# Moving three quarters of the low-part subtractions of a two-term fp32 matmul kernel from VectorE to GpSimd

## The chip, the cores and the metric

The kernel runs on one core of a Trainium2 chip. The metric is device time in microseconds of the whole program, median of 3 runs. A core has five engines, each with an instruction queue of its own that is worked in order: TensorE (PE in the profile), VectorE (DVE), ScalarE (ACT), GpSimd (POOL) and SyncE (SP, which here only issues DMAs). They wait for one another through semaphores.

## The reference

One layer of a decoder trunk for one sequence of 256 tokens, width 2048, in fp32:

```python
mod = silu(c) @ w_ada + b_ada                 # 2048 x 12288; sh1, sc1, g1, sh2, sc2, g2
h = rms_norm(x, norm1_w) * (1 + sc1) + sh1
proj = h @ w_in                               # 2048 x 7168: aq ak av | hq hf hi hg
y = concat(dilated_window_attention(rope(aq), rope(ak), av), hgrn2(hq, hf, hi, hg)) @ w_out
x = x + g1 * y
h = rms_norm(x, norm2_w) * (1 + sc2) + sh2
u = causal_depthwise_conv(h @ w_up)           # 2048 x 11264
x = x + g2 * ((silu(u[:5632]) * u[5632:]) @ w_down)
out = rms_norm(x, final_norm_w)
```

Attention has 8 heads of 128 with three dilated windows, HGRN2 is a gated linear recurrence with 8 heads of 128.

## The kernel before

**Units.** Every weight matrix is read once, in units of 256 rows by 512 columns (512 KB, one DMA, 128 partitions by 1024 elements in SBUF). Units have one running number v. Units 0 to 111 are w_in, in 14 groups of eight (groups 0 to 13, in the order hq, hf, hi, hq, hf, hi, aq, ak, av, aq, ak, av, hg, hg); units 112 to 143 are w_out, in four groups; then come w_up and w_down. Constants in the code: OUT0 = 112, UP0 = 144.

**Two terms.** Products are made from fp32 split into a high part in fp32r and a low part. For each unit ScalarE copies `wraw` to `whi` (the high part, L521), and then the low part is `wlo = wraw - whi`, a subtraction with two inputs in SBUF. TensorE then multiplies high by high, high by low and low by high. `wraw`, `whi` and `wlo` are rings of four slots, slot v % 4.

**Who waits for whom.** SP loads unit v once the low part of unit v - 4 is done (`lo_done`). ScalarE makes the high part of v once its load has landed and TensorE has finished unit v - 4. The low part needs the high part and the same TensorE unit. TensorE starts unit v once its low part is done. So after TensorE has finished unit s, both parts of unit v = s + 4 are made, and they are needed when TensorE has gone through the three units s + 1 to s + 3. All four queues are written out as a loop over s = 0 to 143, and at each step s other work is hung in behind the split of unit s + 4:

- On DVE, at most steps up to 127, one piece of the modulation product (L1138): `acc += araw * csilu`, 128 by 1024 elements, `araw` a 512 KB block of w_ada from a ring of four.
- On DVE, from step 24 on every eighth step, one HGRN head: levels of products over 256 elements (L1165 to L1167, L1184, L1185) at four steps, and 16 predicated copies out of PSUM (L1194). TensorE forms the scores from them three and seven units after the head's first step (L786, L788, L800).
- From step 72 on, attention heads: maxima, sums and products on DVE (L1207 to L1225), scores and transposes on TensorE (L837, L843).
- On POOL, little: the start values of the accumulators (memsets and DMAs), and four times `rope`, three `tensor_tensor` on 32 partitions by 1024 elements (L464 to L466), at steps 58, 66, 82 and 90. ScalarE swaps the rows for a rope by DMA and waits for the rope before.

`on_pool(v)` says whether POOL or DVE makes the low part of unit v, up to unit 147. Both loops exist: in POOL's,

```python
if on_pool(v):
    slot = v % RING
    gp.wait_ge(s_hi, v + 1)
    gp.wait_ge(s_pe, s + 1)
    gp.tensor_tensor(wlo[:, slot], wraw[:, slot], whi[:, slot].bitcast(F32), ALU.subtract).then_inc(s_lop, 1)
```

and in DVE's the same through `lo_part` (L1129). TensorE and SP wait for `s_lop` or `s_lo` by a table of counts, `LO_COUNT`, built from `on_pool`; the later phases subtract `POOL_LO` from their unit numbers. In the kernel before `on_pool` is always false, so DVE makes all low parts.

Of the kernel before, what the change touches and what calls it, by code (L numbers as in the profile page):

```python
# [42 lines left out]
OUT0, UP0 = PROJ_UNITS, PROJ_UNITS + 32  # L43
# [30 lines left out]

def on_pool(v):

    return False


LO_COUNT = []  # L80
for _v in range(UP0 + 4):
    LO_COUNT.append(1 + sum(on_pool(w) == on_pool(_v) for w in range(_v)))
POOL_LO = sum(on_pool(w) for w in range(UP0 + 4))


# [74 lines left out]
def build(nc, x, c, positions, w_ada, b_ada, norm1_w, w_in, lb_logits, gnorm_w, w_out,  # L160
# [6 lines left out]
    with ExitStack() as ctx:  # L167
# [175 lines left out]
        def lo_done(eng, v):  # L343

            eng.wait_ge(s_lop if on_pool(v) else s_lo, LO_COUNT[v])
# [1108 lines left out]
```

## Time and profile before

| | |
|---|---|
| time of the whole program, median of 3 runs | 1405.55 us (1405.3 to 1417.64) |
| the profiled execution: its own time | 1405.55 us |
| its span, first to last instruction | 1403.5 us |
| mean granted TensorE clock | 0.953 |
| PE, DVE, ACT, POOL busy in the span | 1239.0, 1068.4, 568.2, 57.2 us |
| the steps that the change touches (129 to 633 us) | about 504 us of the span |

The profiled execution's own time is the median, and 2.05 us of it lie outside the span. DVE's instructions overlap at their ends, so that one 1.23 us subtraction takes 1.15 us of DVE's time from start to start; "busy" counts overlapping time once. A busy PE is not PE at its peak, since the ends of matmuls are modelled.

### The profile page before, as it was taken

What the parts mean: (1) busy time and instruction counts of PE and PEld (TensorE: products, weight loads), DVE (VectorE), ACT (ScalarE), POOL (GpSimd) and SP (SyncE); (2) the same over time, 40 slices, a digit from 0 to 9 for tenths busy, and PEclk for the clock granted to TensorE, in tenths of its full rate; (3) what the DMA queues carried; (4) which work ended last, traced back from release to release, by engine and by line L of the source; (5) the groups of instructions that cost most, each with busy time, mean ns of one, the idle gap of its engine ahead of it and who ended that gap; (6) DMA issues with size and microseconds to landing.
All of it is one profiled execution on the core that took longest, in us unless ns stands there. A gap on an engine that the chain in (4) does not pass through costs nothing.

```text
span 1403.5 us, 20210 instructions
## 1 busy us (share of the span) xinstructions
PE 1239.0 (88%) x7005; PEld 1088.8 (78%) x7005; DVE 1068.4 (76%) x1433; ACT 568.2 (40%) x653; POOL 57.2 (4%) x51
## 2 busy tenths in 40 slices
PE   0118999998888999995999999999999999999995
PEld 0118999897778787884888888888888888888884
DVE  5987889798888989956788878888887766545543
ACT  2104434333233445434444444444444444333332
POOL 3000000002110200000000000000000000000000
PEclk9658999999998999998999999999999999999998
DMA  9894987765565688962877676776665575555551
GB/s 379 349 384 166 397 306 246 245 234 198 178 217 168 213 296 293 344 211 78 305 236 239 231 239 230 245 240 227 209 194 185 189 251 199 194 195 195 195 194 76
DMA packets 136831, 328.75 MB, mean 234 GB/s; under 512 B 9797, under 2 KB 10038, under 8 KB 131778
## 3 DMA queue, kind: packets, MB, share of 16 engines
q1 hardware_dynamic: 134592, 316.71, 64.8%
q0 software_dynamic: 1376, 8.52, 1.6%
q10 hardware_dynamic: 802, 2.72, 0.6%
q8 instruction: 37, 0.61, 0.2%
q14 instruction: 24, 0.20, 0.0%
HBM read 323.19 MB, written 4.19 MB: 233 GB/s over the span
## 4 chain that ended last, share of the span: by engine, by line
PE 80%; DVE 11%; DMA 3%; issue 3%; ACT 2%; DVEq 0%; ACTq 0%; SPq 0%
PE bank L964 23%; PE bank L966 12%; PE bank L987 6%; PE bank L989 6%; PE bank L988 6%; PE bank L761 4%; PE bank L775 4%; PE bank L763 4%; PE bank L777 4%; PE bank L764 4%; PE bank L776 4%; DMA astart<-in_w_ada 3%; DVE wlo L1129 2%; DVE acc L1061 2%; ACT whi L521 1%
## 5 line engine op out<-in xcount | busy, mean ns | idle before, releaser
L1129 DVE TENSOR_TENSOR wlo<-wraw,whi 128x1024 fp32r<-128x1024 f32 x404 | 497.5, 1233 | 278.4 <-ACT whi L521 276.2
L521 ACT ACTIVATE whi<-wraw 128x1024 fp32r<-128x1024 f32 x408 | 431.9, 1060 | 682.0 <-PE bank L966 243.7
L964 PE MATMUL bank<-h,whi 128*128 128x512 f32 x1408 | 490.2, 392 | 2.4 <-DVE wlo L1129 2.3
L966 PE MATMUL bank<-h,wlo 128*128 128x256 f32 x1408 | 394.9, 280 | 0.0
L964 PEld LDWEIGHTS bank<-h,whi 128*128 128x128 f32 x1408 | 264.0, 188 | 61.0 <-DVE wlo L1129 2.7
L966 PEld LDWEIGHTS bank<-h,wlo 128*128 128x128 f32 x1408 | 266.8, 190 | 0.0
L761 PE MATMUL bank<-h,whi 128*128 128x256 f32 x512 | 150.9, 295 | 4.9 <-DVE wlo L1129 4.4
L763 PE MATMUL bank<-h,whi 128*128 128x256 f32 x512 | 148.3, 290 | 0.0
L764 PE MATMUL bank<-h,wlo 128*128 128x256 f32 x512 | 147.9, 289 | 0.0
L987 PE MATMUL bank<-whi,act_hi 128*128 128x512 f32 x352 | 137.0, 389 | 0.3 <-DVE evt L1328 0.3
L989 PE MATMUL bank<-whi,act_lo 128*128 128x512 f32 x352 | 136.9, 389 | 0.0
L988 PE MATMUL bank<-wlo,act_hi 128*128 128x512 f32 x352 | 136.9, 389 | 0.0
L1138 DVE SCALAR_TENSOR_TENSOR acc<-araw,small,acc 128x1024 f32<-128x1024 f32 x96 | 126.2, 1314 | 0.5
L761 PEld LDWEIGHTS bank<-h,whi 128*128 128x128 f32 x512 | 101.8, 199 | 5.4 <-DVE wlo L1129 4.6
L763 PEld LDWEIGHTS bank<-h,whi 128*128 128x128 f32 x512 | 101.8, 199 | 0.2
L764 PEld LDWEIGHTS bank<-h,wlo 128*128 128x128 f32 x512 | 101.7, 199 | 0.0
L775 PE MATMUL bank<-whi,h 128*128 128x512 f32 x192 | 78.8, 410 | 0.0
L987 PEld LDWEIGHTS bank<-whi,act_hi 128*128 128x128 f32 x352 | 66.1, 188 | 14.7 <-issue 1.1
L989 PEld LDWEIGHTS bank<-whi,act_lo 128*128 128x128 f32 x352 | 66.1, 188 | 13.8
L988 PEld LDWEIGHTS bank<-wlo,act_hi 128*128 128x128 f32 x352 | 66.1, 188 | 13.6
L777 PE MATMUL bank<-whi,h 128*128 128x512 f32 x192 | 76.2, 397 | 0.0
L776 PE MATMUL bank<-wlo,h 128*128 128x512 f32 x192 | 75.9, 395 | 0.0
(200 smaller groups left out, 1247.7 us busy)
## 6 DMA issues: line engine op xcount, KB each, us to landing
wraw<-in_w_up SPq DMA_DIRECT2D x176, 512.0 KB, 3.5
araw<-in_w_ada SPq DMA_DIRECT2D x128, 512.0 KB, 5.1
wraw<-in_w_in SPq DMA_DIRECT2D x112, 512.0 KB, 4.0
wraw<-in_w_down SPq DMA_DIRECT2D x88, 512.0 KB, 3.5
astart<-in_w_ada SPq DMA_DIRECT2D x32, 1024.0 KB, 7.3
wraw<-in_w_out SPq DMA_DIRECT2D x32, 512.0 KB, 5.1
x<-in_x ACTq DMA_DIRECT2D x1, 2048.0 KB, 18.4
x<-in_x POOLq DMA_DIRECT2D x1, 2048.0 KB, 11.5
```

The source lines that it names most:

```text
L521: act.activation(whi[:, slot], wraw[:, slot], ACT.Copy).then_inc(s_hi, 1)
L761: pe.matmul(out, whi[:, slot, k, cols], h[:, kk, 0, :], start=(kk == 0 and f % 2 == 0), stop=False, skip_group_check=True)
L763: pe.matmul(out, whi[:, slot, k, cols], h[:, kk, 1, :], start=False, stop=False, skip_group_check=True)
L764: last = pe.matmul(out, wlo[:, slot, k, cols], h[:, kk, 0, :], start=False, stop=(kk == KT - 1), skip_group_check=True)
L775: pe.matmul(out, hi(kk, tok), whi[:, slot, k, :], start=first, stop=False)
L777: last = pe.matmul(out, lo(kk, tok), whi[:, slot, k, :], start=False, stop=end)
L964: pe.matmul(out, whi[:, slot, k, cols], h[:, kk].rearrange("p a t -> p (a t)"), start=(kk == 0), stop=False, skip_group_check=True)
L966: last = pe.matmul(out[:, 0:SEQ], wlo[:, slot, k, cols], h[:, kk, 0, :], start=False, stop=(kk == KT - 1), skip_group_check=True)
L987: pe.matmul(ps[bank0 + b], hi(kk, b), whi[:, slot, k, :], start=first, stop=False)
L988: pe.matmul(ps[bank0 + b], hi(kk, b), wlo[:, slot, k, :], start=False, stop=False)
L989: last = pe.matmul(ps[bank0 + b], lo(kk, b), whi[:, slot, k, :], start=False, stop=end)
L1129: dve.tensor_tensor(wlo[:, slot], wraw[:, slot], whi[:, slot].bitcast(F32), ALU.subtract).then_inc(s_lo, 1)
```

## The change

`on_pool` becomes true for 91 of the units 4 to 139. In the w_in units those with v % 8 of 0, 1, 3, 4, 5 and 7, but not the ones with v % 8 = 4 in groups 7, 8, 10 and 11; in the w_out units the odd ones up to 139. DVE keeps 53 of the units up to 143 and all later ones. Nothing else is changed; the semaphore counts follow from the table.

```diff
 def on_pool(v):
 
-    return False
+    if v < 4 or v >= UP0 - 4:
+        return False
+    if v >= OUT0:
+        return v % 2 == 1
+    return v % 8 not in (2, 6) and not (v // 8 in (7, 8, 10, 11) and v % 8 == 4)
```

Lines from here on stand four higher in the changed kernel (L1129 becomes L1133, L464 becomes L468).

GpSimd's queue, around the first two ropes (steps 58 and 66). `rsw` holds the swapped rows, `sinr` and `cosr` the tables, `acc` the accumulator. Before:

```order
L439 DMA acc<-in_b_ada 1x16x64
L464 ISA
L464 TENSOR_TENSOR rsw<-rsw,sinr 32x1024
L465 TENSOR_TENSOR proj<-proj,cosr 32x1024
L466 TENSOR_TENSOR proj<-proj,rsw 32x1024
L464 TENSOR_TENSOR rsw<-rsw,sinr 32x1024
```

and in the changed kernel:

```order
L443 DMA acc<-in_b_ada 1x16x64
L478 TENSOR_TENSOR wlo<-wraw,whi 128x1024 x9
L468 TENSOR_TENSOR rsw<-rsw,sinr 32x1024
L469 TENSOR_TENSOR proj<-proj,cosr 32x1024
L470 TENSOR_TENSOR proj<-proj,rsw 32x1024
L478 TENSOR_TENSOR wlo<-wraw,whi 128x1024 x5
```

Low parts now stand ahead of and behind each rope in the same queue.

VectorE's queue, in the HGRN head that starts at step 72, from the piece of its first step to the first softmax maximum. Before:

```order
L1138 SCALAR_TENSOR_TENSOR acc<-araw,small,acc 128x1024
L1129 TENSOR_TENSOR wlo<-wraw,whi 128x1024
L1165 TENSOR_TENSOR tot<-tot 128x32x2
L1166 TENSOR_TENSOR qp<-qp,tot 128x256
L1167 TENSOR_TENSOR ks<-ks,tot 128x256
L1165 TENSOR_TENSOR tot<-tot 128x16x2
L1166 TENSOR_TENSOR qp<-qp,tot 128x256
L1167 TENSOR_TENSOR ks<-ks,tot 128x256
L1207 TENSOR_TENSOR smask<-bank,tab 128x384
L1208 TENSOR_REDUCE small<-smask 128x1
```

and in the changed kernel:

```order
L1142 SCALAR_TENSOR_TENSOR acc<-araw,small,acc 128x1024
L1169 TENSOR_TENSOR tot<-tot 128x32x2
L1170 TENSOR_TENSOR qp<-qp,tot 128x256
L1171 TENSOR_TENSOR ks<-ks,tot 128x256
L1169 TENSOR_TENSOR tot<-tot 128x16x2
L1170 TENSOR_TENSOR qp<-qp,tot 128x256
L1171 TENSOR_TENSOR ks<-ks,tot 128x256
L1211 TENSOR_TENSOR smask<-bank,tab 128x384
L1212 TENSOR_REDUCE small<-smask 128x1
```

The low part between the piece and the levels is gone, and with it the wait for ScalarE and TensorE that it held there; what is left on DVE is in its old order.

## Rows read from the trace of the kernel before

**Rows 1.** Page, part 1: busy time and share of the span, by engine.
```profile
PE 1239.0 (88%) x7005; PEld 1088.8 (78%) x7005; DVE 1068.4 (76%) x1433; ACT 568.2 (40%) x653; POOL 57.2 (4%) x51
```
**Rows 2.** Windows: length, PE, PEld, DVE, ACT, POOL busy, clock, DMA share, GB/s.
```profile
129.00:145.00 16.00, 14.36 (x107) 14.36 (x108) 13.09 (x11) 7.17 (x8) 0.00 (x0) 0.89 0.85 315
145.00:191.60 46.60, 46.60 (x305) 42.78 (x305) 38.72 (x33) 21.41 (x23) 1.44 (x2) 1.00 1.01 381
191.60:303.30 111.70, 109.74 (x821) 104.80 (x820) 98.62 (x197) 45.57 (x66) 1.44 (x2) 0.98 0.71 240
303.30:536.50 233.20, 203.95 (x1256) 184.09 (x1254) 203.42 (x346) 91.01 (x141) 35.51 (x16) 0.93 0.64 216
536.50:590.70 54.20, 52.50 (x235) 42.46 (x236) 51.42 (x61) 23.51 (x28) 0.73 (x1) 1.00 0.96 358
590.70:632.50 41.80, 41.74 (x181) 33.54 (x179) 23.53 (x24) 16.15 (x17) 2.31 (x2) 1.00 0.60 202
```
**Rows 3.** Waits of DVE, 145 to 592 us: total, times, longest.
```profile
DVE wlo L1129 <- ACT whi L521: 49.5, 44, 4.3
```
**Rows 4.** Waits of PE, same stretch.
```profile
PE bank L786 <- DVE ks L1167: 12.6, 2, 6.4
PE bank L837 <- DVE mlo_a L1225: 9.6, 2, 9.2
PE bank L843 <- DVE prob L1221: 7.0, 5, 2.6
```
**Rows 5.** POOL's timeline: start, duration, line, operation.
```profile
313.68 3.42 POOL L464 TENSOR_TENSOR rsw<-rsw,sinr 32x1024 f32<-32x1024 f32 x1 [54.44 <-DMA rsw<-proj]
317.06 3.31 POOL L465 TENSOR_TENSOR proj<-proj,cosr 32x1024 f32<-32x1024 f32 x1
...
417.39 2.34 POOL L464 TENSOR_TENSOR rsw<-rsw,sinr 32x1024 f32<-32x1024 f32 x1 [50.68 <-DMA rsw<-proj]
419.70 2.37 POOL L465 TENSOR_TENSOR proj<-proj,cosr 32x1024 f32<-32x1024 f32 x1
...
463.24 3.24 POOL L466 TENSOR_TENSOR proj<-proj,rsw 32x1024 f32<-32x1024 f32 x1
```
**Rows 6.** DVE's timeline beside those rows.
```profile
313.55 1.29 DVE L1138 SCALAR_TENSOR_TENSOR acc<-araw,small,acc 128x1024 f32<-128x1024 f32 x1
314.75 3.43 DVE L1129 TENSOR_TENSOR wlo<-wraw,whi 128x1024 fp32r<-128x1024 f32 x1
318.10 2.40 DVE L1165 TENSOR_TENSOR tot<-tot 128x64 f32<-128x64 f32 x1
...
416.34 1.68 DVE L1194 COPY_PREDICATED amat<-lvm,bank 128x128 f32<-128x128 uint8 x8
...
464.17 0.41 DVE L1225 TENSOR_TENSOR mlo_a<-bank,mhi_a 128x256 fp32r<-128x256 f32 x1
```
**Rows 7.** DVE's timeline in group 1, undisturbed.
```profile
145.10 1.23 DVE L1129 TENSOR_TENSOR wlo<-wraw,whi 128x1024 fp32r<-128x1024 f32 x1 [0.46 <-ACT whi L521]
146.25 1.28 DVE L1138 SCALAR_TENSOR_TENSOR acc<-araw,small,acc 128x1024 f32<-128x1024 f32 x1
```
**Rows 8.** Predicated copies (L1194) alone in two windows: length, DVE busy.
```profile
191.60:303.30 111.70, 11.74 (x56) 0.98 0.71 240
303.30:536.50 233.20, 15.11 (x72) 0.93 0.64 216
```
**Rows 9.** DVE groups by shape, 120 to 650 us.
```profile
L1252 DVE TENSOR_TENSOR ytmp<-bank,g1b 128x512 f32<-128x512 f32 x8 | 5.5, 688 | 0.1
...
L1207 DVE TENSOR_TENSOR smask<-bank,tab 128x384 f32<-128x384 f32 x8 | 4.4, 550 | 0.1
...
L1225 DVE TENSOR_TENSOR mlo_a<-bank,mhi_a 128x256 fp32r<-128x256 f32 x8 | 3.3, 417 | 0.0
...
L1218 DVE TENSOR_REDUCE small<-prob 128x1 f32<-128x256 f32 x8 | 3.3, 410 | 0.0
L1209 DVE TENSOR_REDUCE small<-smask 128x1 f32<-128x256 f32 x8 | 3.3, 409 | 0.0
```

## The prediction

> **What bounds the kernel now.** I read the page first: PE is busy for 88% of the span, DVE for 76% and POOL for 4% [rows 1]. Taken alone that invites moving work to the idle engine. But the change touches only the steps between 129 and 633 us, so I read the windows of those steps next [rows 2], cut at the ends of groups. In groups 1 and 2 (145 to 191.6) PE is busy all the time and sets the pace. In groups 3 to 6 (to 303.3) it still misses only 2 us. In groups 7 to 13 (303.3 to 536.5) it is busy for 203.95 of 233.20 us, at a granted clock of 0.93, while DVE is busy for 203.42: here DVE is what is late. The waits of PE name it: levels of the HGRN heads, the softmax, and what stands behind them in DVE's queue [rows 4]. DVE for its part stands idle for 49.5 us, all of it ahead of a low part whose high part isn't made yet [rows 3]: in each step DVE first waits for TensorE and ScalarE and then has too much to do. In the first two w_out groups (536.5 to 590.7) DVE is busy for 51.4 of 54.2 us. In the last window it has 18 us to spare.
>
> **What the change does to DVE.** It takes 91 subtractions of DVE's 144 up to unit 143. One takes 1.15 us from start to start [rows 7]. If POOL worked beside DVE without touching it, that would be 105 us less on DVE. The rows of rope say that it doesn't. A POOL `tensor_tensor` of 1024 elements with two SBUF inputs takes 2.34 to 2.37 us when DVE leaves it alone, at 417 and 419 us [rows 5]. At 313.68 such an operation starts while DVE is in a piece that ends at 314.84, and it takes 3.42 us: it waited 1.1 us. DVE's next subtraction, issued at 314.75, takes 3.43 us in place of 1.23: it ends at 318.18, about 1.1 us after the POOL operation's end at 317.10. The next POOL operation takes 3.31, the next DVE one (a product of 64 elements) 2.40 [rows 5, 6]. So two-input operations of the two engines run one after the other, in turns, and the later one stands still. Not every DVE operation is held: eight predicated copies out of PSUM take 1.68 us at 416.34 with a POOL operation starting inside them at 417.39 and taking its bare 2.34, and a subtraction with one input in PSUM takes 0.41 at 464.17, inside POOL's row of 463.24 [rows 5, 6].
>
> The Trainium skill says the same as a rule (SBUF — State Buffer, "Who interferes with whom"): a DVE instruction with two SBUF inputs contends with a GpSimd instruction that reads SBUF, as an exclusive lock, and one with at most one SBUF input outside the two-port modes doesn't. By these rows the trace agrees, 3.43 against 0.41 us. By the rule the sum is the forecast's; had the lock not held, it would be that of rival A.
>
> So each moved subtraction gives DVE 1.15 us back and holds the shared way for about 2.35: **+1.20 us** of work that must be done in turn, less what POOL does while DVE is in an operation that isn't held. The price of a 128-partition subtraction on POOL is in no row; rope's are on 32 partitions. From below I bound it by rope's 2.34, from above by the 3.42 that rope takes with its wait in it; I take 2.35, since the number of elements in a row is the same.
>
> **The sum**, window by window: DVE's busy time [rows 2], plus 1.20 us for each moved subtraction whose step lies there, less half of the time in operations that aren't held (POOL is at work about half the time), plus a quarter of DVE's former idle time. The quarter is a choice: the low parts that stay still wait for ScalarE, but two of eight and not eight of eight.
> - Groups 1 and 2, 12 moved: 38.72 + 14.4 = 53.1 against 46.6, **+6.5**. No operations that aren't held.
> - Groups 3 to 6, 24 moved: 98.62 + 28.8 = 127.4; less 5.9, half of the copies' 11.74 [rows 8]; plus 3.3 (13.1 idle) = 124.8 against 111.7, **+13.1**.
> - Groups 7 to 13, 37 moved: 203.42 + 44.4 = 247.8; less 14.7, half of 15.11 [rows 8] and of 14.3 in reductions and operations on PSUM (4.4, 3.3, 3.3, 3.3) [rows 9]; plus 7.4 (29.8 idle) = 240.6 against 233.2, **+7.4**. It is less per step than before since DVE was the bound here already, and rope's blocking is in the old figure.
> - w_out groups 0 and 1, 8 moved: 51.42 + 9.6 = 61.0, less 1.0 (three of L1252 at 0.69 [rows 9], halved), plus 0.7 = 60.7 against 54.2, **+6.5**.
> - The last window, 4 moved: 23.53 + 4.8 = 28.3 of 41.8, hidden under PE's 41.7. **0**; if the lag of the window before weren't worked off at its start, it would show there as waits of PE.
> - Group 0, 6 moved: 13.09 + 7.2 = 20.3 against 16.0, +4.3. Against it stands slack that is used up once: a low part is due three units after its slot came free, 8.7 us at the 2.9 us a unit of groups 1 and 2 (46.6 over 16), and by now it is done some 2.3 us after (1.06 for the high part, 1.23 for itself), so DVE may fall 6.4 us behind before PE notices. Together **-2.1**.
>
> Sum +31.4 us, on the profiled execution's 1405.55 us, which is also the median: **1437 us**, 2.2% slower.
>
> **What I cost at nothing.** PE and SP now wait for two semaphores in turn, by the same number of waits. Behind a waiting POOL instruction stand the rest of its low parts, four ropes and the start values of accumulators. A rope of three operations in turns with DVE takes some 10 us, and the low part behind it (unit 63, for instance) is due 8.7 us after its slot came free. Unit 62 stays on DVE, so the one behind rope has a step more; if that isn't enough, PE waits 1 to 3 us at four places, which the bounds hold. SP loads unit v after the low part of v - 4, now some 2 us later. The load has 8.7 us less 2.3, and lands in about 4; where DMAs are busy all the time (share 1.01 in groups 1 and 2 [rows 2]) the slower pace relieves them.
>
> **Bounds.** If all operations that aren't held lie under POOL's and DVE never idles, the windows give +6.5, +4.0 (115.7), -14.8 (218.4), +4.7 and -2.1: -1.7 us, 1404. If nothing overlaps and DVE idles as before, they give +6.5, +28.8, +44.4, +9.6, +4.3: +94 us, 1499. Without overlap and without idle time it is +48 us.
>
> **The rivals.** A: POOL's operation on 128 partitions goes beside DVE's. Then PE alone sets the pace: 0, -2.0, -29.2, -1.7 us in the four windows (its busy time against their length), **1373 us**, faster. For it speaks that DVE's own load falls by a quarter in these steps (81 times 1.15 of 392 us) and that its 49.5 us of waiting [rows 3] loses most of its causes; against it all rows of rope under which a two-input DVE operation lies. It decides by one number: a moved subtraction gains if less than 1.15 of POOL's 2.35 us, 49%, stop DVE. Of what DVE keeps, 17 to 18% is in operations that aren't held (11.74 of 71.0 us in groups 3 to 6, 29.4 of 160.9 in groups 7 to 13), so about 80% of POOL's time is exposed in a full queue. B: no difference, **1405 us**: one port as in the forecast, but POOL's work falls into the gaps that DVE has anyway (49.5 us) and into its copies; the low bound is its price. DVE is also freed from waiting step by step, which could bring back the 29 us that PE lost in groups 7 to 13 and the clock of 0.93. For it speaks that DVE's idle time there (29.8 us) is as large as two thirds of the added 44.4. C: much slower, **1490 us**: the subtraction with fp32r output on 128 partitions takes 3.4 us or more on POOL; 81 of them in the four windows at 1.05 us more each give +85, of which PE's slack hides little.
>
> **How the numbers follow.** The forecast (one way in turns, half of the free operations covered) has a chance of 0.57, B 0.20, A 0.12 and C 0.11. About 1% (14 us) is what a measurement of this kernel can tell from no change. Forecast and C are slower by more: 0.68; B is the same: 0.20; A is faster: 0.12. The range goes from the low bound, 1404, to 1466, which is the forecast's +31 and as much again, between the sum without overlap (1453) and the far bound. Outside are A and C.
>
> **What would show it.** Right: POOL's subtraction with durations of 2.3 us alone and 3.4 beside DVE; DVE's pieces and levels with durations that have 2 us and more in them; DVE busy for nearly all of every window up to the second w_out group; groups 1 and 2 longer by some 3 us each, and PE waiting there for a low part where it had no wait; rows 3's wait nearly gone; everything behind 633 us unchanged, only later. Wrong: DVE's pieces still at 1.28 us on average (A); groups 7 to 13 clearly under 233 us, with PE's clock back at 1.00 (B); POOL's subtraction above 3 us where DVE idles (C).

## The result

The changed kernel takes 1461.9 us (median of 4 runs, 1456.4 to 1464.4) against 1410.1 us (1405.3 to 1417.6) for the kernel before, measured beside it. The ratio is 1.036, with a 95% interval of 1.029 to 1.042: slower, by more than the 1.022 forecast. The busy row of the page after, to be held against [rows 1], shows the work moved:

```profile
PE 1260.8 (86%) x7005; PEld 1098.6 (75%) x7005; DVE 1100.1 (75%) x1342; ACT 568.1 (39%) x653; POOL 296.2 (20%) x142
```

91 instructions left DVE, and DVE is busy for 32 us more, not 105 less. The windows of the changed kernel, cut at the same events as [rows 2] (last unit of groups 0, 2, 6, 13, then the first use of the second and the fourth w_out group; columns as there):

```profile
129.00:145.00 16.00, 14.52 (x108) 14.52 (x109) 6.17 (x2) 6.06 (x6) 14.74 (x9) 0.89 0.69 231
145.00:206.70 61.70, 50.78 (x305) 45.38 (x304) 52.20 (x27) 21.54 (x24) 35.46 (x14) 0.89 0.88 306
206.70:322.20 115.50, 109.11 (x815) 104.51 (x814) 112.68 (x164) 45.51 (x66) 65.36 (x26) 0.99 0.68 236
322.20:583.80 261.60, 211.45 (x1258) 190.62 (x1258) 212.51 (x318) 91.01 (x141) 129.23 (x53) 0.90 0.57 193
583.80:646.60 62.80, 59.12 (x254) 47.03 (x254) 55.98 (x51) 24.93 (x30) 25.29 (x11) 0.97 0.84 304
646.60:687.40 40.80, 37.65 (x160) 29.89 (x160) 22.73 (x22) 15.81 (x16) 12.38 (x6) 1.00 0.66 226
687.40:1463.30 775.90, 747.08 (x3912) 636.57 (x3912) 537.05 (x665) 336.26 (x333) 1.64 (x3) 0.98 0.60 204
```

By their first column, groups 1 and 2 are 15.1 us longer, groups 3 to 6 3.8, groups 7 to 13 28.4, the first two w_out groups 8.6. The last two w_out groups take 3.3 us less than before (40.8 against 44.1, when both are cut at the same event). Groups 1 and 2 were PE's before (46.60 of 46.60 us busy); now PE is busy for 50.78 of 61.70 us, at a granted clock of 0.89. That is a second part of the loss: over all windows but the first and the last PE is busy for 468.1 us against 454.5, with as many matmuls (2792 in the trace against 2798) but a lower granted clock (0.90 against 0.93 in groups 7 to 13 and 0.97 against 1.00 in the first w_out groups too).

**Turns, seen.** POOL's timeline and DVE's beside it at the head of step 64, with the first rope:

```profile
335.70 2.68 POOL L478 TENSOR_TENSOR wlo<-wraw,whi 128x1024 fp32r<-128x1024 f32 x1 [10.33 <-ACT whi L525]
338.34 2.58 POOL L468 TENSOR_TENSOR rsw<-rsw,sinr 32x1024 f32<-32x1024 f32 x1
340.88 2.52 POOL L469 TENSOR_TENSOR proj<-proj,cosr 32x1024 f32<-32x1024 f32 x1
343.48 2.40 POOL L470 TENSOR_TENSOR proj<-proj,rsw 32x1024 f32<-32x1024 f32 x1
345.85 3.32 POOL L478 TENSOR_TENSOR wlo<-wraw,whi 128x1024 fp32r<-128x1024 f32 x1
```

```profile
335.71 0.42 DVE L1189 TENSOR_TENSOR qp<-proj,tot 128x256 f32<-128x256 f32 x1
336.16 2.48 DVE L1169 TENSOR_TENSOR tot<-tot 128x128 f32<-128x128 f32 x1
338.55 2.65 DVE L1170 TENSOR_TENSOR qp<-qp,tot 128x256 f32<-128x256 f32 x1
341.12 2.56 DVE L1171 TENSOR_TENSOR ks<-ks,tot 128x256 f32<-128x256 f32 x1
343.72 3.25 DVE L1142 SCALAR_TENSOR_TENSOR acc<-araw,small,acc 128x1024 f32<-128x1024 f32 x1
346.90 2.40 DVE L1169 TENSOR_TENSOR tot<-tot 128x64 f32<-128x64 f32 x1
```

Five POOL operations follow one another with no gap, and between any two of them DVE gets exactly one through. The rows of DVE's levels end 0.1 to 0.3 us after POOL's each time: a product that takes 0.42 us alone takes 2.65, as it pays for nearly a whole POOL operation.

Some DVE operations with a single input are held too. In the kernel before, beside the rope row of 417.39 to 419.73 [rows 5], stands

```profile
417.92 1.96 DVE L1184 TENSOR_SCALAR ks<-tot 128x256 f32<-128x256 f32 x1
```

which takes 0.28 us elsewhere (median 0.285 of its eight). So POOL's row was at its bare 2.34 us there because it came first, not because DVE left it alone. In the softmax this grows large. Two of its `tensor_scalar` groups, before (120 to 650 us) and after (129 to 690 us):

```profile
L1220 DVE TENSOR_SCALAR prob<-prob,small 128x128 f32<-128x128 f32 x8 | 2.3, 286 | 0.3
L1210 DVE TENSOR_SCALAR small<-small 128x2 f32<-128x2 f32 x8 | 1.9, 242 | 0.3
```

```profile
L1224 DVE TENSOR_SCALAR prob<-prob,small 128x128 f32<-128x128 f32 x8 | 8.9, 1111 | 0.3
L1214 DVE TENSOR_SCALAR small<-small 128x2 f32<-128x2 f32 x8 | 9.5, 1189 | 0.3
```

The reductions between them are not held (0.41 and 0.29 us in both kernels).

POOL's subtraction itself, over all 91 (minimum, median, maximum in ns):

```profile
L478 POOL TENSOR_TENSOR wlo<-wraw,whi x91: 2340/2508/3447, 128.1 to 664.5; 128x1024 fp32r<-128x1024 f32 x91
```

On 128 partitions it takes as long as rope on 32 (2.34 [rows 5]). The waits of PE, 145 to 647 us, against [rows 4] (145 to 592):

```profile
PE bank L847 <- DVE prob L1225: 21.0, 7, 5.9
PE bank L790 <- DVE ks L1171: 20.2, 4, 9.5
PE bank L870 <- DVE acc L1142: 10.7, 2, 9.1
PE bank L841 <- DVE mlo_a L1229: 9.7, 1, 9.7
```

The softmax wait tripled, the one for levels grew by 7.6 us, and one is new in size: the column sums (L870) wait for the 16 pieces of the first accumulator half. And rows 3's wait has not gone. Waits in the whole stretch 120 to 705 us (the first was 71.6 us in 61 waits before, 120 to 650 us):

```profile
DVE wlo L1133 <- ACT whi L525: 72.3, 23, 7.9
ACT whi L525 <- DMA wraw<-in_w_in: 29.5, 15, 3.1
ACT whi L525 <- DMA wraw<-in_w_out: 21.3, 12, 4.2
DVE acc L1142 <- DMA acc<-in_b_ada: 8.8, 1, 8.8
```

In the four windows from 145 to 647 us alone it is 52.3 us in 13 waits, where it was 49.5 in 44. DVE makes little more than a third of the low parts and waits longer for each; ScalarE now waits for loads too, and DVE's first piece for the start value of its accumulator.

**Where the 59.8 us between the two profiled spans are.** For the four windows from 145 to the second w_out group, I split the length into DVE busy and idle. Busy: 433.4 us now (52.20, 112.68, 212.51, 55.98) against 392.2 before. What DVE kept is 392.2 less 81 times 1.15, 299.0. So DVE stood blocked for 134 us in instructions more than before, against 93 us relieved: +41.2. Idle: 68.2 us against 53.5, +14.7; window by window 9.5, 2.8, 49.1 and 6.8, against 7.9, 13.1, 29.8 and 2.8. Together +55.9. The last two w_out groups give back 3.3, and 7.2 us lie behind them, where nothing was changed (last section).

### The profile page after: what moved, and what is told of

It is laid out like the page before. It is cut to its first block, busy times and chain, and to the rows that moved or that the text cites. A ratio compares the mean times of both kernels' runs of the same rounds, so it can differ in the third digit from the quotient of the medians.

```text
span 1463.3 us, 20210 instructions
## 1 busy us (share of the span) xinstructions
PE 1260.8 (86%) x7005; PEld 1098.6 (75%) x7005; DVE 1100.1 (75%) x1342; ACT 568.1 (39%) x653; POOL 296.2 (20%) x142
## 4 chain that ended last, share of the span: by engine, by line
PE 66%; DVE 20%; issue 6%; DMA 5%; ACT 2%; POOL 0%; DVEq 0%; ACTq 0%; SPq 0%; POOLq 0%
PE bank L968 22%; PE bank L970 11%; PE bank L991 5%; PE bank L992 5%; PE bank L993 5%; DVE acc L1142 5%; DMA astart<-in_w_ada 3%; PE bank L779 3%; PE bank L780 3%; PE bank L781 3%; DVE qp L1170 2%; DVE wlo L1133 2%; PE bank L765 2%; PE bank L767 2%; PE bank L768 2%
## 5 line engine op out<-in xcount | busy, mean ns | idle before, releaser
L1133 DVE TENSOR_TENSOR wlo<-wraw,whi 128x1024 fp32r<-128x1024 f32 x313 | 394.0, 1259 | 285.2 <-ACT whi L525 284.7
L968 PE MATMUL bank<-h,whi 128*128 128x512 f32 x1408 | 498.6, 399 | 1.2 <-DVE wlo L1133 1.2
L478 POOL TENSOR_TENSOR wlo<-wraw,whi 128x1024 fp32r<-128x1024 f32 x91 | 239.9, 2642 | 354.8 <-ACT whi L525 354.5
L1142 DVE SCALAR_TENSOR_TENSOR acc<-araw,small,acc 128x1024 f32<-128x1024 f32 x96 | 178.9, 1864 | 13.2 <-DMA acc<-in_b_ada 8.8
L779 PE MATMUL bank<-whi,h 128*128 128x512 f32 x192 | 80.8, 421 | 0.0
L781 PE MATMUL bank<-whi,h 128*128 128x512 f32 x192 | 77.3, 403 | 0.0
```

What stands on the lines that cost most here:

```text
L968: pe.matmul(out, whi[:, slot, k, cols], h[:, kk].rearrange("p a t -> p (a t)"), start=(kk == 0), stop=False, skip_group_check=True)
L1133: dve.tensor_tensor(wlo[:, slot], wraw[:, slot], whi[:, slot].bitcast(F32), ALU.subtract).then_inc(s_lo, 1)
L1142: dve.scalar_tensor_tensor(out=a, in0=araw[:, p % RING], scalar=csilu[:, r:r + 1], in1=a, op0=ALU.mult, op1=ALU.add).then_inc(s_ada, 1)
```

## Experiments

Each was timed in at least 3 rounds beside the kernel before (about 1403 to 1420 us in all of them), and ratios are to that. The edits are to the changed kernel unless said otherwise.

**Four parts of the move, each alone.** The table is narrowed in one line, here for only_early; only_mid keeps units 28 to 59, only_late 60 to 115, only_tail 116 to 139:

```diff
-    if v < 4 or v >= UP0 - 4:
+    if v < 4 or v >= 28:
```

> Only the 18 low parts of units 4 to 27 go to POOL (groups 0 to 2 of steps). Theory 1, port in turns plus delayed start values: groups 1 and 2 are 12 to 16 us longer than before (15.1 in the changed kernel), of which about 9 come from DVE's first piece waiting for an accumulator's start value behind POOL's low parts; 1418 to 1426 us. Theory 2, the loss builds up only when all stages are changed: within 5 us of before.

> Only the 24 low parts of units 28 to 59 go to POOL (groups 3 to 6). Theory 1: DVE is blocked for about 1.7 us by each and relieved of 1.15, so these groups are 3 to 13 us longer; 1409 to 1420 us. Theory 2, a free DVE helps HGRN heads: 1400 or less.

> Only the 37 low parts of units 60 to 115 go to POOL (groups 7 to 13, with ropes and attention). In the changed kernel this stretch was 28 us longer. Theory 1, port held by POOL just when DVE's short chained operations run: 20 to 30 us slower than before, 1427 to 1440 us, PE waits for HGRN levels and softmax over 40 us in sum. Theory 2, the 28 us are a lag handed over from the stages ahead: under 12 us slower.

> Only the 12 low parts of units 117 to 139 go to POOL (w_out). Theory 1: the first two w_out groups lose 4 to 8 us and the last two nothing; 1408 to 1415 us. Theory 2, PE has enough slack there: no difference from before.

| run | moved | time, us | ratio | 95% interval |
|---|---|---|---|---|
| only_early | 18 | 1429.2 | 1.013 | 1.006 to 1.021 |
| only_mid | 24 | 1418.8 | 1.004 | 1.001 to 1.008 |
| only_late | 37 | 1441.8 | 1.022 | 1.014 to 1.029 |
| only_tail | 12 | 1418.7 | 1.001 | 0.998 to 1.005 |

The four excesses add to 4.1%, with the whole at 3.6% (2.9 to 4.2). In the profiles, the stretch up to the last w_out group (634.8 us before, 687.4 with the whole change) is longer by 14.3, 14.7, 32.4 and 8.8 us, 70 in sum against 52.6. So the parts cost alone no less than together, and a lag handed from stage to stage is not needed to explain the loss; that each costs exactly the same in the whole is not shown (groups 3 to 6 grew by 3.8 us there, and only_mid's stretch by 14.7). That w_out loses 4 to 8 us is not borne out; its interval holds zero and 7 us.

**POOL as busy, but reading nothing.**

```diff
-                    gp.tensor_tensor(wlo[:, slot], wraw[:, slot], whi[:, slot].bitcast(F32), ALU.subtract).then_inc(s_lop, 1)
+                    st.then(gp.memset(wlo[:, slot].bitcast(F32), 0.0))
+                    gp.memset(wlo[:, slot].bitcast(F32), 0.0).then_inc(s_lop, 1)
```

> The changed kernel, with each of POOL's 91 subtractions replaced by two memsets of the same tile, one after the other (about 2.2 us, as long, but nothing is read; the low parts of these units are zero, so their product is left out of the result while TensorE still does it). Theory 1, the read port is what costs: DVE's pieces go back to 1.28 us and its levels to 0.42, and the time falls below before, 1370 to 1400 us. Theory 2, it is the order of POOL's queue and the lateness of its low parts: the time stays above 1440 us, with POOL as busy as now.

1387.5 us, ratio 0.979 (0.974 to 0.984). DVE groups by shape, 129 to 640 us (count, busy us, mean ns, idle before and what ended it):

```profile
L1143 DVE SCALAR_TENSOR_TENSOR acc<-araw,small,acc 128x1024 f32<-128x1024 f32 x96 | 127.1, 1324 | 19.9 <-DMA araw<-in_w_ada 11.1 <-DMA acc<-in_b_ada 6.2
L1134 DVE TENSOR_TENSOR wlo<-wraw,whi 128x1024 fp32r<-128x1024 f32 x54 | 67.6, 1252 | 116.0 <-ACT whi L526 116.0
```

and the same two of the changed kernel, 129 to 690 us:

```profile
L1142 DVE SCALAR_TENSOR_TENSOR acc<-araw,small,acc 128x1024 f32<-128x1024 f32 x96 | 178.9, 1864 | 13.2 <-DMA acc<-in_b_ada 8.8 <-DMA araw<-in_w_ada 0.8
L1133 DVE TENSOR_TENSOR wlo<-wraw,whi 128x1024 fp32r<-128x1024 f32 x53 | 76.0, 1436 | 72.3 <-ACT whi L525 72.3
```

The queue, its waits and its order are the same, and POOL takes some 2.0 us for a low part (two memsets of 0.96), where the subtraction had a median of 2.5; the two reads are gone. DVE's pieces fall from 1864 to 1324 ns and the time by 74 us. So the reads of POOL are the cost; a low part that is ready 0.5 us sooner is too small a change for it. That the zeros in these low parts make TensorE itself faster isn't excluded by a run of its own, but the granted clock over the program is 0.960, as in levels_first below, whose values are the real ones. The run also prices the move nearly without contention: 2.1% faster than before. That was the question on which rival A stood.

**The start values.** Units 4 to 7 stay on DVE, so POOL's queue has no low part ahead of the accumulators' start values (3 fewer are moved):

```diff
-    if v < 4 or v >= UP0 - 4:
+    if v < 8 or v >= UP0 - 4:
```

> The changed kernel, but units 4 to 7 stay on DVE, so that POOL sets the start values of the accumulators before its first low part. Theory 1: the 8.8 us that DVE's first piece waited are gone, and with them most of the 9.1 us that PE waited for the column sums: 8 to 12 us faster than the changed kernel, about 1450. Theory 2, the port is the bound of groups 1 and 2 anyway: at most 3 us faster.

1462.5 us, ratio 1.032 (1.028 to 1.036): no different from the changed kernel. The 8.8 us wait is gone from its trace, and the wait for the column sums fell only from 10.7 to 7.9 us. The wait was there, taking it away brought nothing that can be measured, and theory 1 falls. Theory 2 stands: DVE's turns at the port are the bound of groups 1 and 2.

**No low part next to a rope.**

```diff
-    return v % 8 not in (2, 6) and not (v // 8 in (7, 8, 10, 11) and v % 8 == 4)
+    return v % 8 not in (2, 6) and not (v // 8 in (7, 8, 10, 11) and v % 8 in (4, 5, 7))
```

> The changed kernel, but in groups 7, 8, 10 and 11 the units with v % 8 of 4, 5 and 7 stay on DVE, so that no low part stands next to a rope in POOL's queue (8 fewer on POOL). Theory 1, runs of five POOL operations in a row block DVE's levels: PE's wait for levels falls from 20 us to about 13, and the time by 6 to 15 us against the changed kernel. Theory 2, only the number moved counts: 8 of 91, 4 to 5 us.

1459.2 us, ratio 1.031 (1.028 to 1.034). The median is 3 us below the changed kernel's, within the scatter: not told apart from either 4 us or nothing. PE's wait for levels did fall, from 20.2 to 14.2 us, and the one for the softmax rose to 23.1. Theory 1's 6 to 15 us are not there.

**The same number, at two kinds of steps.** All of `on_pool` is replaced by one line; 21 units each. For moved_on_level_steps

```diff
+    return 60 <= v < 116 and v % 8 in (4, 5, 7)
```

and for moved_off_level_steps

```diff
+    return 60 <= v < 116 and v % 8 in (0, 1, 3)
```

> In units 60 to 115 alone, POOL makes the low parts with v % 8 of 4, 5 and 7 (21 of them), which come due at the steps in which DVE works on HGRN levels and ropes run; all others stay on DVE. Theory 1, what a moved low part costs depends on what it meets on DVE (short chained operations pay a whole POOL operation each): clearly more than its pair, 15 to 25 us slower than before. Theory 2, only the number moved counts: 21 of the 37 of only_late's 31 us, about 17 us, for both.

> The pair of moved_on_level_steps: same range, same number (21), but v % 8 of 0, 1 and 3, due at the steps in which DVE has no levels. Theory 1: between 5 us faster and 6 us slower than before. Theory 2: the same as its pair, about 17 us slower.

On: 1408.2 us, 0.997 (0.993 to 1.001). Off: 1432.9 us, 1.015 (1.007 to 1.023). Both theories fall: the number is not what counts, and the sign is the reverse of mine. The windows of groups 7 to 13, first of the one on level steps, then of the other (columns as [rows 2]):

```profile
303.40:535.40 232.00, 206.56 (x1264) 185.74 (x1263) 217.56 (x328) 92.00 (x142) 91.46 (x37) 0.95 0.65 220
```

```profile
303.40:555.30 251.90, 211.66 (x1262) 190.11 (x1262) 207.89 (x328) 92.41 (x142) 89.00 (x37) 0.91 0.61 204
```

On level steps DVE is busy for 9.7 us more: collisions do cost more there (38.3 us blocked for 21 moved, 1.8 each, against 28.6, 1.4 each, what is left of DVE's work being 203.42 less 24.15). But DVE is idle for 14.4 us, against 44.0 off level steps and 29.8 before. Its waits, 303 to 555 us, on level steps and off them (before: 27.4 us in 18 waits):

```profile
DVE wlo L1129 <- ACT whi L521: 5.0, 8, 1.4
```

```profile
DVE wlo L1129 <- ACT whi L521: 41.4, 15, 7.0
```

PE's wait for levels is 5.1 us on level steps and 12.7 off them (12.6 before [rows 4]). A low part in DVE's queue ahead of the levels isn't only 1.15 us of work; it is a wait for ScalarE, and through it for TensorE, in front of operations that TensorE will soon need. Taken out, levels start early and DVE catches up; that paid for the port. Off level steps the port is paid and nothing is had for it.

**The order alone.** If so, the gain needs no POOL. Edit to the kernel before:

```diff
                 v = s + AHEAD
-                if not on_pool(v):
-                    lo_part(v + 1, v % RING, s + 1)
                 for hd in range(HEADS):
                     if s == HGRN_AT[hd] + 8:
                         collect(hd, 1)
...
                     elif s == HGRN_AT[hd] + 5:
                         collect(hd, 0)
+                if not on_pool(v):
+                    lo_part(v + 1, v % RING, s + 1)
```

> The kernel before (all low parts on DVE), with one change of order: in each step DVE's copies and levels of an HGRN head go ahead of the low part instead of behind it, so they don't wait for TensorE and ScalarE of that step. Theory 1, before is bound in groups 4 to 11 by DVE waiting for a high part and being late afterwards: PE's 12.6 us wait for levels goes, 5 to 20 us faster than before. Theory 2, only DVE's amount of work counts: no difference.

1384.3 us, ratio 0.979 (0.975 to 0.982). The waits of PE, 145 to 592 us:

```profile
PE bank L843 <- DVE prob L1221: 9.5, 5, 5.1
PE bank L866 <- DVE acc L1138: 4.9, 2, 3.6
PE bank L800 <- issue: 1.8, 1, 1.8
```

The waits for levels (12.6 us) and for attention scores behind them (9.6) [rows 4] are gone or down to 0.2, with the same instructions on every engine. Groups 3 to 6 take 107.9 us (111.7 before) and groups 7 to 13 215.7 (233.2). This supports the explanation of the pair above. The same edit made to the changed kernel:

> The changed kernel with the order of levels_first: DVE's copies and levels of a head ahead of the low part that it still makes. If the port in turns is the bound, the order helps little, since most low parts have left DVE's queue: 0 to 12 us faster than the changed kernel, still over 25 us slower than before. If DVE waiting for high parts is what is left of the loss, it falls to before or below.

1455.7 us, ratio 1.031 (1.022 to 1.039). PE's wait for levels falls from 20.2 to 1.5 us here too (145 to 647 us), but waits for the softmax (24.4, from 21.0), for the column sums (15.1, from 10.7) and for a low part (13.0, from 1.8) stand in its place. With three quarters of the low parts on POOL the port is what bounds, and the order brings at most a few us.

**Further in the same direction:** the low part behind attention and gating as well, only the pieces left behind it.

> The kernel before with all other DVE work of a step except the pieces ahead of the low part (levels_first, and the attention and gating operations too). Theory 1, the softmax waits of PE (7 to 10 us) also come from DVE waiting for a high part ahead of them: 2 to 10 us faster than levels_first. Theory 2, the low part gets later and PE waits for it: no better than levels_first.

1383.4 us, ratio 0.981 (0.974 to 0.988). PE's softmax wait falls to 3.0 us (300 to 600 us), but the times of this and levels_first can't be told apart. Both are faster than either kernel of this case.

## Why the prediction was right and where it was off

The direction, the mechanism of turns and the range held; the size was too small, and part of the way from the port to the time was not the one forecast. Point by point:

- **Turns at the port**: right, and shown by pool_no_read, where POOL's reads alone make 74 us. The 128-partition subtraction cost what was taken for it (2.34 alone, 2.35 used). Rival A, no contention, is excluded for this operation, and its price of 1373 us was near what pool_no_read gave without the reads (1387). Rival C's 3.4 us is only the longest blocked case. What the prediction lacked is that `tensor_scalar` with one input is held too: the two softmax groups above take 14.2 us more.
- **Half of the operations that aren't held covered**: mis-sized. I expected 81 times 2.35 less 21.6, 168.8 us of blocking; it was 134, 1.66 us for each moved subtraction. In groups 1 and 2, where DVE has nothing but held operations, it was 27.3 us for 12, 2.3 each, as forecast. In groups 7 to 13 it was 51.6 for 37, 1.4 each: the rest of POOL's time fell where DVE waited or was in an operation that isn't held.
- **A quarter of DVE's former idle time**: this is the step that failed. 11.4 us were expected and 68.2 measured. In groups 3 to 6 the quarter held (3.3 expected, 2.8 measured); in groups 7 to 13 it was 7.4 against 49.1. The argument was that few low parts are left that could wait. Those few were enough: 13 waits in the four windows took 52.3 us, more than 44 did before. The chain of work that ended last shows why, here around step 72 of the changed kernel (start, length; shorter pieces left out):

```profile
366.38 1.79 PE bank L804 x16
371.25 1.07 ACT whi L525
372.34 1.23 DVE wlo L1133
373.56 1.30 DVE amat L1198 x7
375.35 2.54 DVE qp L1189
377.98 2.32 issue
380.30 2.58 DVE qp L1170
382.88 2.50 DVE ks L1171
385.40 3.24 DVE acc L1142
389.55 0.80 PE bank L790 x2
```

  TensorE finishes, then ScalarE makes the high part, then DVE its low part and, held by POOL, the levels, and only then TensorE goes on. Blocked in turns, then idle in turns, the three engines shared the time rather than overlapping. The two errors, -35 and +57 us, partly cancel: that 52 us came against 31 forecast, and not nearly 90, is in part luck. Groups 7 to 13 alone, with +7.4 forecast and +28.4 measured, are 21 us of the shortfall.
- **Groups 1 and 2, +6.5**: 15.1. By the rule of the sum a quarter of the 7.9 us that DVE idled there should have been added, and in the far bound all of it: +14.4 in place of +6.5. Both were left out without a reason. DVE's busy time there was forecast well (53.1, measured 52.2); the rest is 9.5 us idle, behind PE's stop of 9.1 us at the column sums, a wait that wasn't priced. Pieces stand at the end of DVE's steps and are read by TensorE at one place, so DVE's lag showed there and not at a low part.
- **What I cost at nothing**: POOL's start values did come late (8.8 us), and loads too, over 50 us of waits of ScalarE for them. The first cost nothing when taken away; the second wasn't tried apart.
- **The last window at 0**: right as an upper bound, it gave 3.3 us back. **Groups 3 to 6, +13.1**: only 3.8 in the whole; there each moved low part blocked DVE for 1.7 us, where 2.1 were forecast, and DVE's idle time fell from 13.1 to 2.8 us. **w_out's first groups, +6.5**: 8.6 in this profile, but alone (only_tail) not told from zero.
- **The signs named beforehand**: POOL's 2.3 and 3.4 us and DVE's long rows came. DVE busy for nearly all of every window did not in groups 7 to 13 (212.5 of 261.6 us), the wait of rows 3 stayed, groups 1 and 2 grew by 15.1 us in place of some 6, and PE waited there for the column sums (9.1 us) far more than for a low part (1.8).
- **The granted clock** was no term of the sum: PE is busy for 13.6 us more with as many matmuls.
- **Rival B** had a true part in it that I gave away too cheaply: DVE freed from waiting step by step was worth some 30 us, as levels_first shows. I had it as a by-product of relieving DVE; it is a matter of where a waiting instruction stands.

Of the 28.4 us in groups 7 to 13, the waits of PE there name the softmax (16.3 us, from 4.3) and the levels (18.7, from 12.6); its wait for the column sums is 1.6 us in both kernels, and it is busy for 7.5 us more. Not settled is how much each would give back alone, as no run moved them apart.

## What to carry to other kernels

Before work goes to an idle engine, ask what the two engines share. Here a row of the trace of before showed it: rows of two engines that end one after the other, DVE's at nearly three times its usual length (3.43 us for 1.23). When operations run in turns, a short one can pay nearly the other's whole length (2.65 us for 0.42), so the price goes by the meetings more than by DVE's own amount of work; it was 1.4 to 2.3 us for each moved subtraction.

An instruction that waits belongs behind the ones that don't, if those are due sooner. Read a queue for its waits before its busy time: the same instructions in another order gave 2%, more than any placement on GpSimd that was tried and computes the same.

An engine's idle time needn't vanish because its work does. If engines wait for one another in a ring, estimate the ring, not each share.

## What the runs showed that I had not expected

- DVE's two-input operations stay at their bare length while POOL writes without reading: 96 pieces at a mean of 1324 ns beside 182 memsets of 0.96 us, with four ropes in the same stretch. A one-input `tensor_scalar` doesn't: beside a memset it takes 1.12 us in place of 0.28, and ends 0.1 us after it (pool_no_read, POOL and then DVE):

```profile
341.58 0.96 POOL L478 MEMSET wlo<- 128x1024 f32 x1 [5.53 <-ACT whi L526]
```

```profile
341.56 1.12 DVE L1189 TENSOR_SCALAR ks<-tot 128x256 f32<-128x256 f32 x1
```

- The stretch behind the last w_out group, with the same instructions in all kernels, comes in two lengths. In the profile of before it is 768.7 us, in that of the changed kernel 775.9, both with PE without waits over most of it. In windows of 100 us of the w_up phase, the first of the kernel before, the second of pool_no_read:

```profile
700.00:800.00 100.00, 100.00 (x579) 88.19 (x578) 82.66 (x107) 46.81 (x45) 0.00 (x0) 1.00 0.71 237
```

```profile
675.70:775.70 100.00, 100.00 (x568) 86.67 (x567) 81.46 (x105) 46.20 (x45) 0.00 (x0) 1.00 0.74 233
```

  579 against 568 matmuls at the same full granted clock. Both lengths (766.7 to 768.7 and 775.9 to 777.5 us, nothing between) occur among the profiles of the experiments, with edits of each kind, so 7 us of the 60 between the profiled spans needn't be the change's, and differences under 10 us between the whole spans of single profiles say nothing. What sets it stays open.
